# A hybrid decoder step on eight cores: other latencies, a norm lead and a wider weight ring in the planner of instruction order

## The diff under test

Three edits in the planner. A DMA's modelled delay before its bytes move is 5.0 us instead of 3.5 (GpSimd's queue) or 4.5 instead of 2.0 (the others), and the delay behind them 1.7 or 2.5 us instead of 1.2. All operations that `norm` records, its TensorE transposes among them, have 0.06 of a phase taken from their virtual time. And the second stream may hold 8 instead of 7 of the 10 weight buffers. No operation is added, removed or altered.

```diff
     def __init__(self):
         self.all = []
         self.key = (0, 0)
+        self.lead = 0.0
...
-        o.fn, o.dma, o.nbytes, o.lead, o.prio = fn, dma, nbytes, lead, prio
+        o.fn, o.dma, o.nbytes, o.lead, o.prio = fn, dma, nbytes, lead + self.lead, prio
...
-                d0, w = max(t + (3.5 if e == "pool" else 2.0), ring[e]), o.nbytes / DMA_BW
+                d0, w = max(t + (5.0 if e == "pool" else 4.5), ring[e]), o.nbytes / DMA_BW
...
                 ring[e] = d0 + w
-                o.fin = ring[e] + 1.2
+                o.fin = ring[e] + (1.7 if e == "pool" else 2.5)
...
-        pW = mkpool("wt", 10, 2048, BF16, dma=True, fifo=True, margin=0.4, caps={0: 7, 1: 7})
+        pW = mkpool("wt", 10, 2048, BF16, dma=True, fifo=True, margin=0.4, caps={0: 7, 1: 8})
...
+        NLEAD = 0.06
...
         def norm(st, bl, gain):
+            S.lead = NLEAD
+            norm_blocks(st, bl, gain)
+            S.lead = 0.0
+
+        def norm_blocks(st, bl, gain):
             for blk in bl:
```

## What the kernel has to compute

```python
def _rms(x, g):
    xf = x.astype(jnp.float32)
    y = xf * lax.rsqrt(jnp.mean(xf * xf, axis=-1, keepdims=True) + EPS)
    return (y * g.astype(jnp.float32)).astype(x.dtype)

def _ffn(x, g, w_gate, w_up, w_down):
    h = _rms(x, g)
    return x + (jax.nn.silu(h @ w_gate) * (h @ w_up)) @ w_down

# layer 0: x += [sliding-window attention | chunked gMLP](rms(x)) @ w_out_ab ; x = _ffn(x)
# layer 1: x += HGRN2(rms(x)) @ w_out_c ;                                     x = _ffn(x)
```

## Where the time went without the edit

| | us |
|---|---|
| median of 3 runs (lowest to highest) | 1672.18 (1671.01 to 1674.11) |
| the profiled execution | 1671.38 |
| its span on the slowest core | 1669.8 |
| PE busy (share of the span) | 1576.3 (94%) |
| DVE busy | 997.5 (60%) |
| ACT busy | 624.5 (37%) |
| POOL busy | 456.4 (27%) |
| PE busy from 0 to 120 us of the span | 33.11 + 53.34 |

### Profiler output for the unedited kernel

One profiled execution on the slowest core, in us unless ns is written; L12 is line 12 of the kernel. 1 busy time (PEld: TensorE's weight loads), 2 busy tenths in 40 slices (PEclk: granted clock), 3 DMA queues, 4 the chain that ended last, 5 costly groups with the idle time before them and its releaser, 6 DMA issues.

```text
span 1669.8 us, 35006 instructions; the slowest of 8 cores (1641.0 to 1669.8 us)
## 1 busy us (share of the span) xinstructions
PE 1576.3 (94%) x11690; PEld 979.4 (59%) x11831; DVE 997.5 (60%) x2111; ACT 624.5 (37%) x1173; POOL 456.4 (27%) x778
## 2 busy tenths in 40 slices
PE   4899999999999999989998999998998999999998
PEld 2455446766656765556564767566554468676443
DVE  4775645765557776546544665478677567654332
ACT  2754424544226643234312332254441256422100
POOL 3452122212222223321313322234344222122110
PEclk9999999999999999989999999999999999999999
DMA  9689799969959989987698758689998756355541
GB/s 202 143 137 161 132 174 179 165 106 173 177 109 192 160 156 182 187 198 195 180 205 229 137 106 174 128 171 191 187 186 198 161 135 135 114 169 189 169 159 73
DMA packets 76526, 272.36 MB, mean 163 GB/s; under 512 B 8656, under 2 KB 10352, under 8 KB 76320
## 3 DMA queue, kind: packets, MB, share of 16 engines
q0 software_dynamic: 56800, 204.50, 65.6%
q1 hardware_dynamic: 13120, 47.74, 8.2%
q10 hardware_dynamic: 6432, 17.88, 3.1%
HBM read 374.36 MB, written 44.60 MB: 251 GB/s over the span
## 4 chain that ended last, share of the span: by engine, by line
PE 82%; DMA 9%; issue 3%; DVE 2%; ACT 2%; POOL 1%; SPq 0%; ACTq 0%; DVEq 0%; POOLq 0%
PE bank L1057 35%; PE bank L1077 17%; PE bank L782 10%; PE bank L1117 6%; DMA X<-xin 3%; PE bank L1148 3%; PE bank L1199 3%; DMA X<-sin 2%; PE bank L773 1%; PE bank L931 1%; DMA sts<-X 1%; DMA y<-X 1%; PE bank L996 1%; POOL st L661 1%; DMA wt<-cvt 1%
## 5 line engine op out<-in xcount | busy, mean ns | idle before, releaser
L1057 PE MATMUL bank<-hT,wt 128*128 128x264 bf16 (+3 forms) x4188 | 672.5, 315 | 9.7 <-DVE hT L776 5.5
L1057 PEld LDWEIGHTS bank<-hT,wt 128*128 128x128 bf16 x4224 | 409.5, 98 | 226.4 <-issue 13.8
L648 POOL DMA_DIRECT2D wt<-wall x284 | 160.3, 566 | 643.9 <-PE bank L1057 199.9
L1077 PE MATMUL bank<-wt,af 128*128 128x512 bf16 x1411 | 317.1, 379 | 7.2 <-issue 3.0
L1061 ACT ACTIVATE ft<-bank 128x320 f32<-128x320 f32 (+3 forms) x264 | 122.3, 464 | 414.3 <-PE bank L1057 398.1
L1062 DVE SCALAR_TENSOR_TENSOR ft<-ft,bank 128x320 f32<-128x320 f32 (+3 forms) x264 | 136.9, 521 | 199.3 <-ACT ft L1061 198.3
L1077 PEld LDWEIGHTS bank<-wt,af 128*128 128x128 bf16 x1452 | 139.7, 98 | 165.9 <-issue 5.6
L1083 DVE SCALAR_TENSOR_TENSOR X<-bank,X 128x512 f32<-128x512 f32 (+1 forms) x140 | 93.1, 666 | 144.1 <-PE bank L1077 138.2
L1063 DVE TENSOR_TENSOR af<-ft,bank 128x320 bf16<-128x320 f32 (+3 forms) x264 | 137.4, 521 | 58.1 <-PE bank L1057 42.6
L661 POOL TENSOR_TENSOR st<-st,mhalf 128x1 f32<-128x1 f32 (+5 forms) x153 | 130.8, 855 | 20.6 <-DVE st L832 0.4
L1117 PE MATMUL bank<-wt,hT 128*128 128x256 bf16 x1056 | 129.1, 278 | 2.4 <-DVE hT L776 2.4
(11 more groups left out here) (213 smaller groups left out, 1702.9 us busy)
## 6 DMA issues: line engine op xcount, KB each, us to landing
wt<-wall POOLq DMA_DIRECT2D x260, 512.0 KB, 9.7
wt<-wsc POOLq DMA_DIRECT2D x104, 512.0 KB, 5.8
wsc<-wt SPq DMA_DIRECT2D x44, 512.0 KB, 9.0
X<-xin SPq DMA_DIRECT2D x18, 512.0 KB, 10.9
wt<-wall POOLq DMA_DIRECT2D x24, 384.0 KB, 7.8
y<-X ACTq DMA_DIRECT2D x16, 512.0 KB, 5.5
X<-sin SPq DMA_DIRECT2D x16, 512.0 KB, 8.5
sts<-X ACTq DMA_DIRECT2D x16, 512.0 KB, 8.5
```

The costliest lines, as they stand in the source:

```text
L648: S.op("pool", lambda e: e.dma_start(out=b.ap[:, 0:cols], in_=wall[g][:, 0:cols]), w=[b], dma=b, nbytes=512 * cols, lead=lead, prio=prio)
L1057: i = e.matmul(b.ap[:, 0:n], lhsT=w.ap[:, o + k * 128:o + k * 128 + 128], rhs=hT[st.par][:, k, lo:lo + n], start=(k == 0), stop=(k == 7))
L1077: i = e.matmul(b.ap[0:n], lhsT=act[k].ap[:, st.sl(blk)], rhs=w[k // 4].ap[:, (k % 4) * 512:(k % 4) * 512 + 512], start=(k == 0), stop=(k = ...
```

## Forecast, written ahead of the run

TensorE was taken to bound the kernel. Waits of 6.4 + 5.5 + 5.5 = 17.4 us could be reached, about half closing, so 9 us off 1680 us was rounded into a forecast of 1663 us, range 1647 to 1679.

## On the chip

Change in run time: -0.71%.

The changed kernel takes 1660.97 us, the kernel before 1671.01 us beside it (medians of 7 runs each): a ratio of 0.9929, with a 95% interval of 0.9907 to 0.9952, so 0.7% faster.

What follows compares the result with a forecast made beforehand.

Steps and rivals of the forecast that it cites:

- The bound: Whole kernel: TensorE, busy 94% of the span, sets the time; only some 60 us idle and the clock can be won.
- the clock: Granted clock on the slowest core, 0.987 against 0.995 on the fastest: fewer stalls may give a little more, not added.
- Late tiles: TensorE's waits on state tiles, 6.4 us: planned DMA latencies nearer to those measured should close about half.
- The norm lead: Norm operations go about 10 us ahead; waits for hT and for transposes behind ScalarE, 5.5 us each, about half closed.
- The eighth buffer: Extra weight slot for the second stream: should do nothing, as no wait named a late tile from the main weight array.
- The slowest core: It sets the time, running 28.8 us longer than the fastest on the same instructions; nothing was added for this.

## Afterwards

### Why the size was right, and the reasons only in part

**The cause.** The kernel became 0.7% faster (1671.01 to 1660.97 us, ratio 0.9929, 0.9907 to 0.9952) because its order was planned with longer DMA latencies, so that late tiles hold the slow cores up less. For token and weight tiles the new latencies are nearer to the measured landings (8.7 instead of 4.9 us planned for token tiles, 10.9 measured); for copies of kept weights they are farther away. Whether still longer ones would do better was not tried. With the latencies alone, no norm lead and 7 buffers, the ratio is 0.9887 (0.9855 to 0.992); with the lead and the eighth buffer but the old latencies it is 1.0011 (0.9993 to 1.0029). When nearly all weight bytes are left out so that tiles land early, old and new order take 1646.03 and 1647.47 us: the new order is not shorter, it bears late tiles better.

**The bound.** That TensorE sets the time, and that only its idle stretches and the clock around them could be won, held. The old order lost up to 28.8 us on the slowest core against the fastest, which runs the same instructions; in one stretch of 70 us the slowest had TensorE busy for 63.00 us at a clock of 0.93, the fastest for 70.00 us at 1.00. The profile of the slowest core lists 11690 of the 11831 matmuls that the fastest has, so its busy time is too low, and the 60 us of idle time from which the prediction started too high.

**Late tiles: the right mechanism, sized too small.** The prediction took this term from the waits of TensorE on state tiles, 6.4 us, of which it expected half. With nearly all weight bytes left out the old order drops to 0.9797 of its time, 34 us on a chip where it takes 1680.97 us. That is what the weight traffic costs it, late tiles above all: the new order, with the same bytes left out, is no faster than the old one. The new latencies alone bring back 19 us on that chip (ratio 0.9887). TensorE's waits under a DMA's name miss most of it, in two ways.

First, a late token tile goes through the norm, so TensorE's wait is written down to ScalarE or VectorE. On the slowest core of before the transposes waited 5.37 us under the name of a copy on ScalarE, and ScalarE itself had just stood 5.30 us until a token tile landed. The prediction had this wait in its sum, but as one that the norm lead would close. Elsewhere a load of 13.01 us stands in the chain, and 2.56 us of waiting for a row that ScalarE scales in the list of waits.

Second, the clock. In the 70 us above, TensorE ran at 1.2 GHz behind each of its two longer gaps, from 713 to 716 us and from 745 to 750 us; the prediction spoke of the clock, expected a little more of it from fewer stalls, and left it out of its sum. By the mean clocks, 0.987 over 1669.8 us and 0.995 over 1641.0 us, lower clocks cost the slowest core some 22 us and the fastest some 8, an estimate: about half of the 28.8 us between the two. The chain of the slowest core would have shown the size: 9% of it was DMA, some 150 us, before, and 5% after.

**The norm lead: a wrong step.** The prediction counted 11.0 us of waits, for hT and for norm transposes behind ScalarE, and half of them as gain from the lead. Of these 5.37 us were the late token tile. The wait for hT did fall, from 5.5 to 2.3 us, and with the latencies alone it stood at 5.1 us, so the lead may well have closed it; but no time follows from that. The lead together with the buffer gave 1.0011 without the latencies, on loads that land early the order with the lead took 1647.47 us and the old one 1646.03, and the kernel with the latencies alone (1661.43 us) is as fast as the whole change (1660.97 us, on another chip). The predicted total, 9 us where 10 were measured, was luck: a term for which the runs show no gain made up for one that was far too small.

**The eighth buffer.** It was expected to do nothing. The gain comes without it. It does change the order on every engine, with the lead and without; no run differs from another in this alone, so what it is worth by itself is not known.

**The slowest core.** The prediction saw the 28.8 us between the cores and added nothing for it. It was the whole gain of the profiled executions: the spread went to 8.4 us while the middle core stayed at 1653 to 1655 us. On the chip where the kernel before took 1680.97 us the middle core gained too, from 1654 to 1671 us in ten executions to 1653 to 1656 us in three with the latencies alone. Which core is slow is not fixed: in two executions of the kernel before on that chip, the same core took 1648.8 us once and 1675.0 us another time.

**What stays open.** Which latencies matter is settled in the main. With only SyncE's and ScalarE's lengthened (token and state loads, stores) the slowest of one die's four cores took 1654.9 to 1659.1 us in seven executions, and 1661.2 to 1676.7 us in ten of the kernel before. With only GpSimd's lengthened (weight loads) it took 1663.5 to 1667.1 us in three, so whether these add something stays open, and so does which of the other transfers matter.

### What to carry to other kernels

Where a static order is planned from a cost model, compare its latencies with the measured median from issue to landing under full load, for each queue. The order that expected token tiles after 4.9 us, where 10.9 were measured, cost next to nothing on the fastest core (1641.0 us; with weight bytes left out the cores took 1640.6 to 1645.9 us) and 28.8 us more on the slowest. Look at all cores before looking at the waits: here a slowest core 28.8 us behind another with the same instructions was the sign of a brittle order, and the chains of the two side by side showed where. Price a late tile from the chain, with the operations between it and TensorE and the clock behind the gap, not from the waits that bear a DMA's name alone.

### What the runs showed of the hardware

The landing time of a DMA depended much on the rest of the traffic. The token tiles of 512 KB took 10.9 us to land with the core's DMA at a mean of 163 GB/s, and 7.3 us with 47 GB/s, the same queue and size. The Trainium skill, in "DMA: Bandwidth & Descriptors" under "Latency and other measured facts", says that a lighter HBM load makes the fixed cost of a DMA smaller; the direction agrees with these two numbers. By the fit that the same page of the Trainium skill gives for a DMA issued by GpSimd, under "Anatomy of one DMA — SWDGE (gpsimd) path", about 2.0 us and the bytes at 436 GB/s, a copy of a kept weight of 512 KB would land in about 3.2 us, an estimate; the trace of the kernel before has 5.8 us under load, and the measurement decides.

Leaving out most of the weight traffic took 2% off a kernel whose list of waits showed 11 us of waiting for DMA on its slowest core. The spread of the cores was 20 to 32 us with it and 4 to 7 us without, and the middle core took 1654 to 1671 us with it and 1642 to 1643 us without.

A gap on TensorE was often followed by a stretch at half clock, but not always: on the slowest core of before the granted clock was 0.50 from 745 to 750 us, behind a gap of 4.28 us, and 1.00 from 1086 to 1096 us, behind one of 3.06 us.
